# Moving projection products between stages of a hybrid decoder step: index tiles first, recurrent tiles into the sample attention

## The chip, the cores and the metric

The kernel runs on one core of a Trainium2 chip. A core has four engines that compute: PE (TensorE, the matrix engine), DVE (VectorE), ACT (ScalarE) and POOL (GpSimd). A fifth, SP (SyncE), issues most of the DMA transfers here. Each engine follows its own instruction stream, and the streams meet only at semaphores. The metric is device time in microseconds (us) of one execution.

## The reference

One inference step of a one-layer decoder for a prompt (256 tokens) and a sample group (8 sequences of 8 tokens), 320 tokens in all, width 2048. Cut to what matters here:

```python
f = rmsnorm(x, g_mix) @ w_in                 # 2048 -> 3328 recurrent + 4176 attention columns
q, k, v, iq, ik, iw = split(f[attention])    # 16 heads x 64; index queries, index keys, index weights
scores = sum_h relu(iq_h . ik) * iw_h        # for prompt and for samples (1024 cached index keys)
sel = top_k(scores)                          # 64 keys of 256 (prompt), 256 of 1032 (samples)
at = softmax(q . k[sel] / 8 + bias) @ v[sel] # samples: keys and values from paged caches
rw = rwkv7(token_shift(f[recurrent]))        # recurrent group, with state
x += concat(rw, at) @ w_out
x += cross_attention(rmsnorm(x))
x += moe(rmsnorm(x))                         # 32 experts, two per token
y = rmsnorm(x)
```

All arithmetic is in float32.

## The kernel before

The program is a row of stages; between two stages all engines meet at a barrier, and the stage's semaphores are cleared.

**The projection** `f` is made in 59 tiles of 128 columns for all 320 tokens. A tile is 16 products (one per 128 rows of `w_in`), and a product appears in the trace as two matmul records, since float32 takes two passes. `Projection.multiply` issues a given number of products, so a stage can put products between its own matmuls; `take` has ACT copy a finished tile out of PSUM; `load` has SP fetch the next chunk of weights (2 MB for two tiles) into one of two buffers, which needs the tiles of two chunks earlier to be finished. Tiles 0 to 32 are the attention columns (q, k, v, index queries, and last the index keys and weights), tiles 33 to 58 the recurrent ones.

**The stages around the change:**
- `project` norms the input and makes all 33 attention tiles. Meanwhile SP builds the bias tables through DRAM (`rev_d`, `tp_d`, `bs_d`) and fetches the samples' 64 pages of index keys. For each page `load_page` reads the page number into a register and issues one 32 KB transfer. SP asks for one weight chunk after each eight pages.
- `dsa_prepare` turns k and v, makes the prompt's index dots in 32 units, and selects on DVE; 112 products lie between.
- `sample_scores` makes the samples' index scores, with 64 products between.
- `dsa_prompt` is the prompt's attention in 16 units of two heads, with 8 products in each; DVE does the samples' selection (32 turns over 64 x 1088 scores) between the units. The last 112 products follow in one row.
- `sample_attention` takes the 8 samples in turn. For each, PE turns the key pages in 16 steps (L1545), makes the logits (L1530), turns the probabilities (L1574) and multiplies with the value pages (L1585). It holds no projection products.
- The recurrent part, the output projection, the cross attention and the routing follow, and then `experts`: 16 pairs of experts. Per pair PE does the hidden products (L2327, eight units of weights), the scatter of the pair before (L2341), the gather for the next pair (L2310) and the output products (L2369, four units). After the first four units, after the eighth and after the outputs PE waits for its own last matmul and then raises a semaphore (`h_made`, `y_made`) for ACT and DVE.

The order is written out by hand in each engine's stream. What an engine has in its stream behind a wait stays behind it, on SP as well.

Of the kernel before, what the change touches and what calls it, by code (L numbers as in the profile page):

```python
# [131 lines left out]
def build(nc, I, O, C):  # L132

    st = ExitStack()
    with st:
# [16 lines left out]
        with ExitStack() as tmp:  # L152
            al = lambda n, s, d=F32: tmp.enter_context(nc.sbuf_tensor(n, s, d))
            S = {"vt": al("vt", [P, 3, AT]), "cd": al("cd", [P, CONSTS["c_dsa"].shape[1]]), "qn": al("qn", [P, HP, SS]), "kn": al("kn", [P, HP, SS]),
                 "pti": al("pti", [1, DB * NPG], I32), "nms": al("nms", [SS, KEYS]), "ao": al("ao", [P, HP, TOK]), "ss": al("ss", [P, DB, RWT])}
            with ExitStack() as tmp1:
                al = lambda n, s, d=F32: tmp1.enter_context(nc.sbuf_tensor(n, s, d))
                S.update(ik2=al("ik2", [P, TOK]), ikw=al("ikw", [P, 3, 80]), nm=al("nm", [P, 2, SP_]), iqs=al("iqs", [P, DB, HP, 2, T]),
                         wts=al("wts", [P, 576]), fa=al("fa", [P, ATT, TOK]))
                S["ht"] = al("ht", [P, KT, TOK])  # L160
                S["ki"] = fr[:, 13:, :].rearrange("p n c -> p (n c)")[:, 0:DB * NPG * HD].rearrange("p (b n d) -> p b n d", b=DB, n=NPG)
                pj = Projection(nc, sems, bank, al("w", [P, 2, KT, PCH]), S["ht"], S["fa"], fr, I["w_in"][0].rearrange("(kt p) n -> p kt n", p=P))
                project(ph, I, C, pj, rev_d, tp_d, bs_d, S)
                sems.clear()
                dsa_prepare(ph, I, O, C, pj, S)
                sems.clear()
                with ExitStack() as tmp2:
                    S["sc"] = tmp2.enter_context(nc.sbuf_tensor("ssc", [SS, KEYS], F32))
                    sample_scores(ph, I, pj, S)
                    sems.clear()  # L170
                    dsa_prompt(ph, I, O, pj, tp_d, S)
                    sems.clear()
            sample_attention(ph, I, O, bs_d, ao_d, S)
            sems.clear()
# [123 lines left out]
AT_CHUNKS = ATC // PCH + 1  # L298
FILL_PREP, FILL_SCORES = 112, 64


class Projection:
# [4 lines left out]
    def __init__(self, nc, sems, bank, w, ht, fa, fr, win):  # L307
        self.bank, self.w, self.ht, self.fa, self.fr, self.win = bank, w, ht, fa, fr, win
# [5 lines left out]
    def chunk(self, n):  # L314
        return n // 2 if n < ATT else AT_CHUNKS + (n - ATT) // 2

    def last_tile(self, c):
        return min(2 * c + 1, ATT - 1) if c < AT_CHUNKS else ATT + 2 * (c - AT_CHUNKS) + 1

    def bank_no(self, n):  # L320
        if n < ATT:
            return n % 4
        if n < ATT + FILL_PREP // KT:
            return 6 + n % 2
        return 7 if n < ATT + (FILL_PREP + FILL_SCORES) // KT else 5 + 2 * (n % 2)

    def before(self, n):
        return max([m for m in range(n) if self.bank_no(m) == self.bank_no(n)], default=None)

    def load(self, sp, upto):  # L330
        while self.sp_at < upto:
            c = self.sp_at
            if c >= 2:
                sp.wait_ge(self.made, self.last_tile(c - 2) + 1)
            col = RWP + PCH * c if c < AT_CHUNKS else PCH * (c - AT_CHUNKS)
            width = 80 if c == AT_CHUNKS - 1 else PCH
# [3 lines left out]
    def multiply(self, e, count):  # L340
        for _ in range(count):
            n, k = divmod(self.pe_at, KT)
            c = self.chunk(n)
            j = n % 2 if n < ATT else (n - ATT) % 2
            width = 80 if n == ATT - 1 else P
            if k == 0:
                e.wait_ge(self.s_w[c % 2], 16 * (c // 2 + 1))
                if self.before(n) is not None:
                    e.wait_ge(self.taken, self.before(n) + 1)
            ins = e.matmul(self.bank[self.bank_no(n)][:width, 0:TOK], self.w[:, c % 2, k, j * P:j * P + width], self.ht[:, k, :],  # L350
# [5 lines left out]
    def take(self, a, upto):  # L356
        while self.act_at < min(upto, self.n):
            n = self.act_at
            width = 80 if n == ATT - 1 else P
            a.wait_ge(self.made, n + 1)  # L360
            a.activation(self.fa[:width, n, :] if n < ATT else self.fr[:, n - ATT, :], self.bank[self.bank_no(n)][:width, 0:TOK], ACT.Copy).then_inc(self.taken, 1)
# [3 lines left out]
def project(ph, I, C, pj, rev_d, tp_d, bs_d, S):  # L365
# [34 lines left out]
    with nc.Block() as block:  # L400
        @block.sync
        def _(sp):
# [26 lines left out]
            sp.wait_ge(s_pt, 16)  # L429
            for b in range(DB):  # L430
                for n in range(NPG):
                    load_page(sp, I, pti, ki[:, b, n, :], ci, NPG * b + n).then_inc(s_ki, 16)
                pj.load(sp, 6 + b)
            pj.load(sp, AT_CHUNKS + 2)
# [10 lines left out]
        def _(a):  # L445
# [6 lines left out]
            pj.take(a, ATT)  # L452
# [12 lines left out]
        def _(e):  # L465
# [17 lines left out]
            pj.multiply(e, KT * (ATT - 3))  # L483
# [575 lines left out]
def dsa_prepare(ph, I, O, C, pj, S):  # L1059
# [3 lines left out]
    fa, ik2, vt, ikw, nm, cd = S["fa"], S["ik2"], S["vt"], S["ikw"], S["nm"], S["cd"]  # L1063
    with ExitStack() as tmp:
        al = lambda n, s, d=F32: tmp.enter_context(nc.sbuf_tensor(n, s, d))
        ktok = al("ktok", [P, 2, AT])
        rl = al("rl", [P, 2, SP_])
        acc = al("acc", [P, 2, SP_])
        wk = al("wk", [P, 2, SP_])
        m8 = al("m8", [P, 8])  # L1070
        gt = al("gt", [P, SP_])
        eq = al("eq", [P, SP_])
        cum = al("cum", [P, SP_])
        ones = al("ones", [P, SP_])
        need = al("need", [P, 1])
        wsc = al("wsc", [P, 2, NH])
    s_ik = sem("ik_doubled")
    kt_made, kt_read, s_kv = sem("kv_turned"), sem("kv_read"), [sem(f"kv_out{t}") for t in range(3)]
    dot_made, relu_done, acc_done, dch, wt_made = sem("dots_made"), sem("relu_done"), sem("acc_done"), sem("sel_chain"), sem("wt_made")
    groups = []  # L1080
    for t, (t0, m) in enumerate(TILES):
        groups += [(t, t0, m, 8 + 4 * i, ktok, 4 * i) for i in range(2)] + [(t, t0, m, 16 + 4 * i, vt, 4 * i) for i in range(2)]
        groups.append((t, t0, m, None, ikw, 0))
    NG_ = len(groups)
    units = [(qt, h) for qt in range(2) for h in range(NH)]
    with nc.Block() as block:
        @block.sync
        def _(sp):
            for i in range(2):
                sp.dma_start(ik2[64 * i:64 * i + 64, :], fa[0:64, 32, :]).then_inc(s_ik, 16)  # L1090
            for t, (t0, m) in enumerate(TILES):
                sp.wait_ge(kt_read, 5 * t + 5)
                for src, n, w in ((ktok[:, t % 2, :], "k", AT), (vt[:, t, :], "v", AT), (ikw[:, t, :], "ik", HD)):
                    o_ = O[n + "_p"][0, 0] if t < 2 else O[n + "_s"][0]
                    if n != "ik":
                        o_ = o_.rearrange("s h d -> s (h d)") if t < 2 else o_.rearrange("b s h d -> (b s) (h d)")
                    elif t == 2:
                        o_ = o_.rearrange("b s d -> (b s) d")
                    sp.dma_start(o_[t0 % SP_:t0 % SP_ + m, :], src[:m, 0:w]).then_inc(s_kv[t], 16)
            pj.load(sp, AT_CHUNKS + 5)  # L1100
            for t in range(3):
                sp.wait_ge(s_kv[t], 48)

        @block.tensor
        def _(e):
            for g, (t, t0, m, c, dst, o) in enumerate(groups):
                if g >= 2:
                    e.wait_ge(kt_read, g - 1)
                if c is None:
                    ins = e.transpose(bank[g % 2][:m, 0:80], fa[:80, 32, t0:t0 + m], cw("ident")[:80, :80])  # L1110
                else:
                    for i in range(4):
                        ins = e.transpose(bank[g % 2][:m, i * P:(i + 1) * P], fa[:, c + i, t0:t0 + m], cw("ident"))
                ins.then_inc(kt_made, 1)
                if g == 0:
                    e.matmul(bank[5][:, 0:SS], cdw(cd, "reph")[64:80, :], fa[64:80, 32, SP_:], start=True, stop=True).then_inc(wt_made, 1)
                pj.multiply(e, 2)
            e.wait_ge(kt_read, NG_)
            e.wait_ge(s_ik, 32)
            for n, (qt, h) in enumerate(units):  # L1120
# [6 lines left out]
            pj.multiply(e, FILL_PREP - 2 * NG_ - len(units))  # L1127

        @block.scalar
        def _(a):  # L1130
            for g, (t, t0, m, c, dst, o) in enumerate(groups):
                a.wait_ge(kt_made, g + 1)
                w = 80 if c is None else 512
                if dst is ktok:
                    if t == 2:
                        a.wait_ge(s_kv[0], 48)
                    dst_ = ktok[:m, t % 2, o * P:o * P + w]
                else:
                    dst_ = dst[:m, t, o * P:o * P + w]
                a.activation(dst_, bank[g % 2][:m, 0:w], ACT.Copy).then_inc(kt_read, 1)  # L1140
                pj.take(a, ATT + (2 * g) // KT)
# [1314 lines left out]
```

## Time and profile before

| | us |
|---|---|
| median of three runs | 3114.4 (3112.52 to 3115.48) |
| the profiled execution | 3119.72 |
| its span, first to last instruction | 3117.9 |
| PE busy | 2759.2 (88% of the span) |
| DVE, ACT, POOL busy | 778.7, 440.7, 134.3 |
| mean granted TensorE clock | 0.922 of full speed |

The profiled execution took 5.3 us more than the median. Busy time of an engine is the time in which at least one of its instructions ran. An idle time is put down to what released the engine; a releaser "PEq" or "issue" means that the profile shows no data it waited for. The granted clock is a share of full speed: 1.0 is 2.4 GHz, about 0.5 is 1.2 GHz.

### The profile page before, as it was taken

Reading aid. Unit: us, or ns where it says so; the run is one execution under the profiler, and the core shown is the slowest. Engines: PE = TensorE matmul, PEld = TensorE weight load, DVE = VectorE, ACT = ScalarE, POOL = GpSimd, SP = SyncE. Lnnn points to the kernel's source line nnn. Section 1 sums busy time; section 2 is a strip of 40 time slices with the busy share of each in tenths; the row PEclk is TensorE's granted clock in tenths of the full one; section 3 lists DMA queues with packets and bytes.
Section 4 is the critical chain, followed back from the end, with each engine's and each line's share of the span. In section 5 each row is a group of like instructions: output and inputs, shape, how many; then the busy total and the mean of one; then the engine's idle time right before and its main releaser. Section 6 shows DMA issues by size and latency. Waiting matters only on the chain. (4 is left out here: it accounts for less than half of the span.)

```text
span 3117.9 us, 35762 instructions
## 1 busy us (share of the span) xinstructions
PE 2759.2 (88%) x14320; PEld 1568.5 (50%) x14320; DVE 778.7 (25%) x1357; ACT 440.7 (14%) x881; POOL 134.3 (4%) x108
## 2 busy tenths in 40 slices
PE   7999998988864888884999888999999999999996
PEld 5677565654432667662445555444444444444442
DVE  1000225804117355453100111111111111111113
ACT  2000212214432121210111220000000000000001
POOL 0000001200000222220000000000000000000000
PEclk9999999999976697895999975999999999999998
DMA  5543322448840010102522333999999888999994
GB/s 167 169 149 90 118 81 71 128 176 297 325 145 4 6 23 1 21 6 86 215 97 81 135 110 111 373 351 348 348 347 346 338 323 329 347 346 347 347 346 192
DMA packets 291811, 611.17 MB, mean 196 GB/s; under 512 B 37247, under 2 KB 104638, under 8 KB 273326
## 3 DMA queue, kind: packets, MB, share of 16 engines
q1 hardware_dynamic: 286557, 592.96, 52.0%
q10 hardware_dynamic: 4080, 14.19, 1.2%
q0 software_dynamic: 1056, 2.40, 0.5%
q8 instruction: 81, 1.33, 0.2%
q14 instruction: 37, 0.30, 0.0%
HBM read 599.08 MB, written 13.96 MB: 197 GB/s over the span
## 5 line engine op out<-in xcount | busy, mean ns | idle before, releaser
L350 PE MATMUL bank<-ht,w 128*128 128x320 f32 (+1 forms) x1888 | 536.8, 439 | 1.8 <-DMA w<-in_w_in 1.3
L2327 PE MATMUL bank<-wexp,fr 128*64 128x512 f32 x2048 | 459.8, 596 | 1.0 <-DVE fr L2242 0.9
L350 PEld LDWEIGHTS bank<-ht,w 128*128 128x128 f32 (+1 forms) x1888 | 353.5, 191 | 158.0 <-issue 19.0
L2327 PEld LDWEIGHTS bank<-wexp,fr 128*64 128x64 f32 x2048 | 171.7, 137 | 263.0 <-issue 262.0
L2310 PE MATMUL bank<-fr,hn 128*128 128x128 f32 (+1 forms) x1536 | 284.6, 318 | 11.4 <-DVE fr L2235 6.0
L2310 PEld LDWEIGHTS bank<-fr,hn 128*128 128x128 f32 (+1 forms) x1536 | 218.5, 196 | 87.7 <-issue 25.5
L2369 PE MATMUL bank<-wexp,fr 128*64 128x512 f32 x1024 | 223.3, 594 | 11.0 <-ACT fr L2292 11.0
L2252 DVE TENSOR_TENSOR x<-x,bank 128x512 f32<-128x512 f32 (+1 forms) x192 | 131.5, 685 | 274.2 <-PE bank L2341 274.2
L2341 PE MATMUL bank<-fr 128*128 128x512 f32 (+1 forms) x384 | 184.0, 619 | 6.5 <-PE bank L2327 4.7
L2369 PEld LDWEIGHTS bank<-wexp,fr 128*64 128x64 f32 x1024 | 72.1, 137 | 151.9 <-issue 137.1
L1798 PE MATMUL bank<-wmix,fr 128*128 128x512 f32 x256 | 112.8, 602 | 18.5 <-DMA wmix<-in_w_out 18.5
L2341 PEld LDWEIGHTS bank<-fr 128*128 128x128 f32 (+1 forms) x384 | 52.4, 171 | 137.3 <-DVE x L2252 109.2
L2242 DVE TENSOR_TENSOR fr<-bank,prm 128x512 f32<-128x512 f32 x64 | 44.3, 692 | 245.0 <-PE bank L2310 245.0
L1545 PE MATMUL bank<-cm,kp 128*128 128x128 f32 x512 | 75.4, 296 | 33.6 <-ACT ktr L1599 16.3
L2292 ACT ACTIVATE fr<-bank 128x512 f32<-128x512 f32 x16 | 9.6, 597 | 655.0 <-PE bank L2361 655.0
L1545 PEld LDWEIGHTS bank<-cm,kp 128*128 128x128 f32 x512 | 58.9, 149 | 64.6 <-issue 34.8
L1798 PEld LDWEIGHTS bank<-wmix,fr 128*128 128x128 f32 x256 | 49.1, 193 | 80.7 <-issue 61.2
L1599 ACT ACTIVATE ktr<-bank 128x512 f32<-128x512 f32 x128 | 70.3, 595 | 67.2 <-PE bank L1545 67.1
L1154 DVE MEMSET ones<- 128x256 f32 x1 | 0.3, 272 | 293.4 <-PEq L225 293.4
L739 POOL TENSOR_TENSOR bx<-tm,cm 128x1024 f32<-128x1024 f32 (+1 forms) x24 | 45.0, 1892 | 549.6 <-ACT tm L764 549.5
L2262 DVE TENSOR_TENSOR fr<-fr,gates 128x384 f32<-128x384 f32 x16 | 8.9, 558 | 239.0 <-PE bank L2317 239.0
L2270 DVE TENSOR_TENSOR fr<-fr,bank 128x512 f32<-128x512 f32 x16 | 11.0, 688 | 226.8 <-PEq L2331 226.8
(408 smaller groups left out, 2675.5 us busy)
## 6 DMA issues: line engine op xcount, KB each, us to landing
wexp<-in_w_e SPq DMA_DIRECT2D x384, 1024.0 KB, 11.9
w<-in_w_in SPq DMA_DIRECT2D x29, 2048.0 KB, 8.5
kp<-in_cache_k SPq DMA_DIRECT2D x64, 512.0 KB, 5.6
vp<-in_cache_v SPq DMA_DIRECT2D x64, 512.0 KB, 5.6
wmix<-in_w_out SPq DMA_DIRECT2D x3, 4096.0 KB, 13.3
wmix<-in_w_out SPq DMA_DIRECT2D x2, 2048.0 KB, 10.7
wmix<-in_w_ck SPq DMA_DIRECT2D x1, 4096.0 KB, 14.9
wmix<-in_w_cv SPq DMA_DIRECT2D x1, 4096.0 KB, 14.8
```

The source lines that it names most:

```text
L350: ins = e.matmul(self.bank[self.bank_no(n)][:width, 0:TOK], self.w[:, c % 2, k, j * P:j * P + width], self.ht[:, k, :], start=(k == 0), st ...
L739: g.tensor_tensor(dst[:m, p_, 0:E, :], tm[:m, p_, col, :].unsqueeze(1).to_broadcast([m, E, P]), em.to_broadcast([m, E, P]), ALU.mult).then ...
L1545: ins = e.transpose(bank[g % 2][:, n * P:(n + 1) * P], kp[:, 4 * i + n, hp * P:(hp + 1) * P], cw("ident"))
L1599: a.activation(ktr[:, g % 8, :], bank[g % 2][:, :], ACT.Copy).then_inc(ktr_read, 1)
L1798: ins = e.matmul(bank[n % 4][:m, :], lhs(k), w[:, c % 2, k, :], start=(k == 0), stop=(k == KT - 1))
L2242: v.tensor_tensor(xg[:, 4 * q:4 * q + 4, :], bank[6 + q % 2][:, :].rearrange("p (k s) -> p k s", k=4), pcol("g_ffn")[:, 4 * q:4 * q + 4].u ...
L2252: v.tensor_tensor(xs, xs, bank[6 + i % 2][:m, :], ALU.add).then_inc(sc_read, 1)
L2270: v.tensor_tensor(u2, u1, bank[1][:, :], ALU.mult).then_inc(u_done, 1)
L2310: ins = e.matmul(bank[6 + q % 2][:, (k % 4) * P:(k % 4 + 1) * P], hn[:m, t, k * P:(k + 1) * P], oh[:m, t, :], start=(t == 0), stop=(t == 2))
L2327: ins = e.matmul(half(bank[u // 4], a_), xg[:, kk, SLOTS * a_:SLOTS * a_ + SLOTS], w[:, u % RING, a_, DE * k:DE * k + DE], start=(kk == 0) ...
L2341: e.matmul(bank[6 + i % 2][:m, :], sg[:, t0:t0 + m], ys[:, CH * c:CH * c + CH], start=True, stop=True).then_inc(sc_made, 1)
L2369: ins = e.matmul(half(bank[2 + c], a_), ut[:, f, SLOTS * a_:SLOTS * a_ + SLOTS], w[:, u % RING, a_, CH * c:CH * c + CH], start=(f == 0), s ...
```

## The change

The attention tiles get another order: index keys and weights first (80 columns, a chunk of their own), then the index queries, k, v, and q. `project` makes the first nine tiles only. `dsa_prepare` and `sample_scores` become one stage, `dsa_select`, with the other 24 tiles (384 products) between and behind its steps, both selections on DVE, and the doubling of index keys on POOL instead of DVE; k and v are turned at its end. `dsa_prompt` keeps 96 recurrent products, six in a unit, and writes its output to DRAM at its end. The other 320 recurrent products move into `sample_attention`: one after each turn of a key group, four after each part of the turned probabilities, 14 between the two halves of the value products. There the value buffer holds four pages instead of eight: the second half is fetched when the first has been used. The token shift runs in seven groups of four tiles instead of four of eight, and the shifted rows leave at the end of the stage. In `experts`, ACT and DVE wait on `w_used`, which PE's matmuls raise, and PE's two waits for itself and the extra semaphores go.

```diff
 class Projection:
...
+        at_tiles = [32] + list(range(24, 32)) + list(range(8, 24)) + list(range(8))
...
+        self.cols = [(RWP + 4096, 80)] + [(RWP + P * i, PCH) for i in at_tiles[1::2]] + [(P * i, PCH) for i in range(0, RWT, 2)]
+        self.chunk = [0] + [1 + (n - 1) // 2 for n in range(1, ATT)] + [17 + (n - ATT) // 2 for n in range(ATT, self.n)]
...
 def project
...
             pj.load(sp, 4)
+            sp.wait_ge(s_pt, 16)
+            for b in range(DB):
+                for n in range(NPG):
+                    load_page(sp, I, pti, ki[:, b, n, :], ci, NPG * b + n).then_inc(s_ki, 16)
 
             sp.wait_ge(rv_read, 3)
             sp.dma_start(rev_d, rv).then_inc(s_rv, 16)
-            pj.load(sp, 5)
...
-                pj.load(sp, 6 + b)
-            pj.load(sp, AT_CHUNKS + 2)
+            pj.load(sp, 7)
...
-            pj.multiply(e, KT * (ATT - 3))
+            pj.multiply(e, KT * (K0 - 3))
...
+def dsa_select(ph, I, O, pj, S):
...
+            e.wait_ge(s_ik, 32)
+            e.wait_ge(ikw_read, 3)
+            for n, (qt, h) in enumerate(units):
...
+            pj.multiply(e, KT * (Q0 - tail))
+            e.wait_ge(pj.taken, Q0)
...
+                pj.multiply(e, 10)
+            pj.multiply(e, KT * ATT - pj.pe_at)
...
 def dsa_prompt
...
+            pj.load(sp, 19 + FILL_PROMPT // KT // 2)
+            sp.wait_ge(o_read, len(units))
+            sp.dma_start(ao_d[:, :, 0:SP_], ao[:, :, :]).then_inc(s_ao, 16)
+            sp.wait_ge(s_ao, 16)
...
 def sample_attention
...
+    FILL_TURN, FILL_P, FILL_O = 1, 4, 14
...
+                sp.wait_ge(o_half, b + 1)
+                values(b, 1)
+                pj.load(sp, first_chunk + (tiles_by(16 * FILL_TURN + FILL_B * (b + 1)) - first_tile) // 2)
+                if b + 1 < DB:
+                    sp.wait_ge(o_made, b + 1)
+                    values(b + 1, 0)
...
+                    if n % 4 == 0:
+                        e.wait_ge(pt_read, 3 * b + n // 4 + 1)
+                        if n < 8:
+                            e.wait_ge(s_v[n // 4], 64 * (b + 1))
...
+                    if n == 3:
+                        ins.then_inc(o_half, 1)
+                        fill(e, FILL_O)
...
 def experts
...
-                a.wait_ge(h_made, 2 * g + 1)
+                a.wait_ge(w_used, g * UNITS + (4 + RING))
...
-                e.wait_ge(w_used, g * UNITS + (u + 1 + RING))
-                e.sem_inc(h_made, 1)
...
-                e.wait_ge(w_used, g * UNITS + (UNITS + RING))
-                e.sem_inc(y_made, 1)
```

SP's stream in `project` before, from the weight chunks for tiles 4 to 7 (`w`) over the bias tables to the first page of index keys (`fr<-in_cache_idx_k`):

```order
L337 DMA w<-in_w_in 128x16x256 [waits f_made] x2
L420 DMA rev_d<-fr 16x1536 [waits rev_read]
L337 DMA w<-in_w_in 128x16x256 [waits f_made]
L423 DMA tp_d<-rev_d 2048x1x384 [waits rev_out]
L426 DMA bs_d<-rev_d 128x1x1024
L428 DMA bs_d<-rev_d 128x1x8 x8
L1349 TENSOR_LOAD pti [waits page_table_in]
L1349 ISA x2
L1350 ISA
L1350 DMA fr<-in_cache_idx_k 128x64
```

The same stream now, from the last of the 64 pages on, all of which stand directly behind the chunks for tiles 3 to 6:

```order
L1416 TENSOR_LOAD pti
L1416 ISA x2
L1417 ISA
L1417 DMA fr<-in_cache_idx_k 128x64
L410 DMA rev_d<-fr 16x1536 [waits rev_read]
L412 DMA tp_d<-rev_d 2048x1x384 [waits rev_out]
L415 DMA bs_d<-rev_d 128x1x1024
L417 DMA bs_d<-rev_d 128x1x8 x8
L324 DMA w<-in_w_in 128x16x256 [waits f_made] x3
```

The chunk for tiles 7 and 8 is the first of the three in the last row: 64 pages and all the bias tables have moved ahead of it.

PE's stream in `sample_attention` before, at the value products of the second sample (`vp` are the value pages, `som` the output to be turned):

```order
L1585 MATMUL bank<-vp,spt 32x256 [waits a_o_read,v_pages_in,a_p_taken]
L1585 MATMUL bank<-vp,spt 32x256 x31
L1585 MATMUL bank<-vt,spt 32x256 x4
L1589 MATMUL bank<-cm,som 128x128 [waits a_o_taken]
L1589 MATMUL bank<-cm,som 128x128
```

The same place now (`ht,w` are projection products):

```order
L1569 MATMUL bank<-vp,spt 32x256 [waits v_pages_in0,a_p_taken,a_o_read]
L1569 MATMUL bank<-vp,spt 32x256 x15
L337 MATMUL bank<-ht,w 128x320 x10
L337 MATMUL bank<-ht,w 128x320 [waits f_taken,win1_in]
L337 MATMUL bank<-ht,w 128x320 x3
L1569 MATMUL bank<-vp,spt 32x256 [waits v_pages_in1,a_p_taken]
L1569 MATMUL bank<-vp,spt 32x256 x15
L1569 MATMUL bank<-vts,spt 32x256 [waits a_p_taken]
```

Fourteen products have come between the halves, with a wait for a weight chunk (`win1_in`) inside them and one for the second four value pages (`v_pages_in1`) behind them.

## Rows read from the trace of the kernel before

**Rows 1.** Busy time by stretch: bounds, length, PE, PEld, DVE, ACT, POOL, clock, DMA share, GB/s.
```profile
29.00:320.00 291.00, 289.65 (x1062) 200.13 (x1062) 0.30 (x2) 15.74 (x35) 0.00 (x0) 0.99 0.44 131
...
497.00:608.00 111.00, 96.76 (x464) 62.77 (x464) 105.84 (x164) 29.60 (x103) 28.51 (x32) 0.97 0.34 105
...
671.00:910.00 239.00, 180.58 (x1611) 101.71 (x1611) 62.34 (x89) 98.84 (x211) 0.00 (x0) 0.91 0.78 289
...
757.30:783.00 25.70, 21.38 (x203) 11.87 (x203) 12.58 (x14) 12.18 (x26) 0.00 (x0) 1.00 0.90 329
...
886.00:910.00 24.00, 10.08 (x93) 5.36 (x85) 0.95 (x2) 4.50 (x15) 0.00 (x0) 0.64 0.49 175
```
**Rows 2.** Timeline, PE in `project`: start, length, instruction, count, idle before and releaser.
```profile
58.87 1.03 PE L482 MATMUL bank<-fr,rb 32*16 32x512 f32 x2
59.83 60.56 PE L350 MATMUL bank<-ht,w 128*128 128x320 f32 x224
121.66 198.38 PE L350 MATMUL bank<-ht,w 128*128 128x320 f32 x736 [1.27 <-DMA w<-in_w_in]
```
**Rows 3.** Timeline, transfers that SP issues in `project`: start, length of the issue.
```profile
86.39 1.87 SPq L423 DMA_DIRECT2D tp_d<-rev_d  x1
...
94.88 8.21 SPq L428 DMA_DIRECT2D bs_d<-rev_d  x8
104.38 8.34 SPq L1350 DMA_DIRECT2D fr<-in_cache_idx_k  x8
113.18 0.40 SPq L337 DMA_DIRECT2D w<-in_w_in  x1
```
**Rows 4.** Transfers by line: queue, count, size of each, median us from issue to landing.
```profile
w<-in_w_in SPq DMA_DIRECT2D x29, 2048.0 KB, 8.5
...
fr<-in_cache_idx_k SPq DMA_DIRECT2D x64, 32.0 KB, 2.6
...
out_y_p<-x SPq DMA_DIRECT2D x2, 1024.0 KB, 3.9
...
ao_d<-ao SPq DMA_DIRECT2D x1, 1024.0 KB, 10.0
...
ik<-fa SPq DMA_DIRECT2D x2, 80.0 KB, 6.2
...
rev_d<-fr SPq DMA_DIRECT2D x1, 96.0 KB, 9.4
```
**Rows 5.** Timeline, SP and PE in `sample_attention`.
```profile
671.13 8.47 SPq L1350 DMA_DIRECT2D kp<-in_cache_k  x8
...
680.30 4.27 PE L1545 MATMUL bank<-cm,kp 128*128 128x128 f32 x20 [8.77 <-DMA kp<-in_cache_k]
...
705.49 5.55 PE L1545 MATMUL bank<-cm,kp 128*128 128x128 f32 x24 [7.11 <-DMA kp<-in_cache_k]
...
882.11 3.66 PE L1585 MATMUL bank<-vp,spt 128*32 128x256 f32 x64 [0.36 <-ACT spt L1615]
...
900.91 6.07 PE L1585 MATMUL bank<-vp,spt 128*32 128x256 f32 x64 [8.40 <-issue]
```
**Rows 6.** Timeline, PE in `dsa_prompt`, the value products of one unit.
```profile
527.81 0.44 PE L1299 MATMUL bank<-pt,vt 128*64 128x128 f32 x4 [0.73 <-ACT pt L1244]
```
**Rows 7.** Waits of PE in `experts`: who for whom, us in total, times, longest.
```profile
PE bank L2317 <- PE bank L2369: 9.8, 15, 0.7
PE bank L2310 <- PE bank L2327: 5.4, 15, 0.4
PE bank L2341 <- PE bank L2327: 4.7, 15, 0.3
```
**Rows 8.** Timeline, PE in `experts`, from a hidden stretch to the gather.
```profile
2317.54 14.21 PE L2327 MATMUL bank<-wexp,fr 128*64 128x512 f32 x63
2332.12 16.97 PE L2310 MATMUL bank<-fr,hn 128*128 128x128 f32 x96 [0.36 <-PE bank L2327]
```
**Rows 9.** The page's costliest groups: line, form, count, busy, mean ns, idle before.
```profile
L2327 PE MATMUL bank<-wexp,fr 128*64 128x512 f32 x2048 | 459.8, 596 | 1.0 <-DVE fr L2242 0.9
```

More of the change, by code:

```diff
@@ L166, in build @@
                 sems.clear()
[L167 to L173, printed above, removed]
+                dsa_prompt(ph, I, O, pj, tp_d, ao_d, S)
+                sems.clear()
+            sample_attention(ph, I, O, pj, bs_d, ao_d, S)
@@ L342, in multiply @@
             n, k = divmod(self.pe_at, KT)
-            c = self.chunk(n)
-            j = n % 2 if n < ATT else (n - ATT) % 2
-            width = 80 if n == ATT - 1 else P
+            c, width = self.chunk[n], self.width[n]
+            j = P * (n - self.chunk.index(c))
             if k == 0:
                 e.wait_ge(self.s_w[c % 2], 16 * (c // 2 + 1))
-                if self.before(n) is not None:
-                    e.wait_ge(self.taken, self.before(n) + 1)
-            ins = e.matmul(self.bank[self.bank_no(n)][:width, 0:TOK], self.w[:, c % 2, k, j * P:j * P + width], self.ht[:, k, :],
+                same = [m for m in range(n) if self.bank_no[m] == self.bank_no[n]]
+                if same:
+                    e.wait_ge(self.taken, same[-1] + 1)
+            ins = e.matmul(self.bank[self.bank_no[n]][:width, 0:TOK], self.w[:, c % 2, k, j:j + width], self.ht[:, k, :],
                            start=(k == 0), stop=(k == KT - 1))
@@ L1080, in dsa_prepare @@
+    kd_done, kit_made, kit_read, sdot_made, srelu_done, sc_made, sc_read = [sem("s_" + n) for n in (
+        "dup", "ki_turned", "ki_taken", "dots", "relu", "scores", "scores_read")]
+    new_dots, new_relu, new_made = sem("s_new_dots"), sem("s_new_relu"), sem("s_new_scores")
     groups = []
     for t, (t0, m) in enumerate(TILES):
[L1082 to L1083 removed]
@@ L1101, in _ @@
+            pj.load(sp, 19)
             for t in range(3):
                 sp.wait_ge(s_kv[t], 48)
+        @block.gpsimd
+        def _(g):
+            for b in range(DB):
+                if b >= 2:
+                    g.wait_ge(kit_made, 2 * (b - 1))
+                g.tensor_copy(kd[:, b % 2, :, :, :], ki[:, b, :, :].unsqueeze(2).to_broadcast([P, NPG, 2, HD])).then_inc(kd_done, 1)
         @block.tensor
         def _(e):
[L1106 to L1117, printed above, removed]
@@ L1126, in _, with turn @@
                 pj.multiply(e, 1)
-            pj.multiply(e, FILL_PREP - 2 * NG_ - len(units))
+            e.wait_ge(relu_done, len(units))
+            e.wait_ge(iqs_ready, 1)
+            for b in range(DB):
+                ins = e.matmul(bank[4][:, SS * b:SS * b + SS], spread_q(b), ik2[:, SP_:], start=True, stop=True)
+            ins.then_inc(new_dots, 1)
+            def turn(b):
+                e.wait_ge(kd_done, b + 1)
+                for i in range(2):
+                    if b:
+                        e.wait_ge(kit_read, 2 * (b - 1) + i + 1)
+                    for n in range(4):
+                        ins = e.transpose(bank[i][:, n * P:(n + 1) * P], kd[:, b % 2, 4 * i + n, :, :].rearrange("p a d -> p (a d)"), cw("ident"))
+                    ins.then_inc(kit_made, 1)
@@ L1130, in _ @@
         def _(a):
[L1131 to L1141, printed above, removed]
+            for t, (t0, m) in enumerate(TILES):
+                a.wait_ge(ikw_made, t + 1)
+                a.activation(ikw[:m, t, :], bank[t][:m, 0:80], ACT.Copy).then_inc(ikw_read, 1)
@@ L1313, in _ @@
                     take(a, n - 1)
-                pj.take(a, first_tile + n // 2)
+                pj.take(a, ATT + 2 * n * fill // KT)
             take(a, len(units) - 1)
-            pj.take(a, pj.n)
+            pj.take(a, ATT + FILL_PROMPT // KT)
         @block.vector
         def _(v):
-            d = chain_of(v, dch)
-            turns_per_unit = top_turns(TOPK_S) // len(units)
-            def select(n, half):
-                for r in range(turns_per_unit * n + half, turns_per_unit * (n + 1), 2):
-                    top_turn(v, d, r, sc[:, :], wk, m8, TOPK_S, KEYS, SS)
-            d(v.memset(ones, 1.0))
             for n, (qt, hp) in enumerate(units):
@@ L1609, in _ @@
             for b in range(DB):
+                base = 16 * FILL_TURN + FILL_B * b
+                turns = 16 * FILL_TURN if b + 1 < DB else 0
                 if b + 1 < DB:
@@ L1625, in _ @@
                     exponent(b + 1)
+            pj.take(a, pj.n)
+            for g, (r0, k) in enumerate(SHG):
+                a.wait_ge(sho_turned, 3)
+                a.activation(shw[:k, g, :], bank[5][:k, g * P:(g + 1) * P], ACT.Copy).then_inc(sho_sb, 1)
         @block.vector
```

489 lines of the change are left out of this document (239 added, 250 removed).

## The prediction

> **What bounds the kernel now.** I read the busy table by stretch first [rows 1]. In the projection stretch PE is busy 289.65 of 291.0 us: this stage has nothing to win, and anything that makes PE wait there is paid in full. In the sample attention PE is busy 180.58 of 239.0 us, so 58.4 us are idle. This is the hole that the moved products could fill. A steady sample takes 25.7 us with 21.38 us of PE work, 4.3 us idle each; the rest of the hole is at its two ends: 8.77 and 7.11 us until key pages land, 8.40 us before the last values [rows 5]. Since PE is the bound nearly everywhere, moving a product from a full stage into a hole gains only as much idle time as it covers. A product costs 60.56 / 112 = 0.54 us [rows 2], so the 320 moved ones are 173 us of work against at most 58 us of hole: the sample attention must grow, and the question is what the idle time of the whole front part does.
>
> Then I read SP's timeline [rows 3], since in this change SP's stream in the projection is written in another order.
>
> **The change part by part.**
>
> *Index pages ahead of the bias tables, on SP.* The change leaves nine tiles in the projection: tile 0 alone in a chunk, then pairs. SP first asks for four chunks, tiles 0 to 6. It then issues all 64 page loads, the bias tables, and only then the chunk for tiles 7 and 8. Before, eight pages stood between two chunks, and even that showed: eight pages and the step to the next chunk took 113.18 - 104.38 = 8.80 us, 1.1 us a page, the chunk was issued at 113.18, and with the usual 8.5 us to landing it came at 121.7, where PE shows 1.27 us of waiting for it [rows 2 to 4].
>
> Now step by step. The fourth chunk needs tile 2, done at 58.87 [rows 2]. With its issue and the step to the first page (94.88 + 8.21 to 104.38, 1.3 us [rows 3]) pages start at about 60.6. 64 x 1.1 = 70.4: they end at 131. Then `rev_d` must land, since `tp_d` reads it: 9.4 us in the trace, where a 2 MB chunk went ahead of it, 2.6 us for a small transfer with none [rows 4]; I take 5, nearer to the small one, as nothing goes ahead of it now: 136. The tables' issue took from 86.39 to 103.09, 16.7 us [rows 3]: 152.7. The chunk lands 8.5 us later, at 161.2. PE makes a tile in 60.56 / 7 = 8.65 us, so tiles 3 to 6 end at 59.83 + 34.6 = 94.4. **PE then waits about 67 us.** Ends: 61 (pages at 8.34 / 8 = 1.04 us, `rev_d` 2.6), 73 (`rev_d` 9.4, the chunk 10.0 like the store that stood behind page loads). No other work of PE can cover this: its stream is in order, and the next tile needs the chunk.
>
> *The selection stage.* All 384 products are the same work at another place. Its first step, the index dots, now waits at once for the doubled index keys, which landed 6.2 us after issue [rows 4]; before, the turning of k and v with 30 products lay over that. Three small transposes remain over it: +4 (0 to 5). Both selections run on DVE in one row; the samples' one cost at most 105.84 us, DVE's whole busy time in the stretch that held it [rows 1]. It starts when the scores are done. From there PE has 160 + 120 + 8 products, 288 x 0.54 = 156 us: covered, cost nothing; without the cover up to 106 us.
>
> *The prompt stage.* Six products in a unit instead of eight, and DVE freed from selecting. PE waited 0.73 us in a typical unit for ACT, which was late because DVE was [rows 6]: with 14 such units 14 x 0.7 = 10 us back. The first bias transfer now stands behind a chunk issued at the end of the stage before (6.2 against 2.6 us [rows 4]): +4. Sum -6 (-10 to +4). At the end the output goes to DRAM and SP waits for it, behind the last chunk: 10.0 us for the same store when it stood behind pages, 3.9 for a store of 1 MB alone [rows 4]. I take 8 more than the barrier had before (+2 to +10).
>
> At both places I take a small transfer to land after a big one issued before it on the same queue, as the index keys did with 6.2 us. The Trainium skill (DMA: Bandwidth & Descriptors, Queues, rings and completion order) says that each DMA engine takes descriptors in ring order, but that completion is not first in, first out per issuing engine. By that a small store could land before the chunk, and the sum would be up to 10 us lower. The 6.2 us speak for waiting in order here.
>
> *The sample attention.* Gains: one product after each key turn covers most of the short waits for ACT; of 4.3 us a sample I take 2.9, over seven samples -20. The second wait for keys, 7.11 us, goes (only four value pages now stand ahead of these keys): -7. Costs: the second half of the values is fetched when the first has been used. Four pages took from 671.13 to 680.30, 9.2 us, from first issue to PE's start [rows 5]; with about 1 us for SP to see the semaphore and read the page number, 10. Fourteen products cover 7.6 of it: 2.5 us a sample, +18, and +2 more at the last sample, which has no products left. And the chunk for products 96 to 127 is requested behind the second value half of sample 1, when 86 products are done: 4 x 1.1 + 8.5 = 13 us against 10 x 0.54 = 5.4 us of cover; the same for products 224 on in sample 4 (12 products of cover). Beyond the value wait counted already some 6 us each: +12. Sum **+5** (-25, if all waits but these vanish, to +30, if every value wait is also 2 us longer). The shifted rows now leave at the end: one small transfer more, +3.
>
> *The experts.* PE waited for itself 9.8 + 5.4 + 4.7 = 20 us [rows 7]. This is the low end. The wait also kept the next matmul from starting in the shadow of the last: matmuls start every 14.21 / 64 = 0.22 us and last 0.60 [rows 8, 9], so a break costs its idle time plus 0.38. Three breaks in 15 pairs: 20 + 45 x 0.38 = 37, the high end. I take **-35**, since nothing else is late there: DVE, ACT and the weights show no other wait of PE at these places.
>
> **Sum.** 67 + 4 - 6 + 8 + 5 + 3 - 35 = **+46 us**. The profiled execution of before took 3119.7, so 3165.7 by it; it is 5.3 us above the median, so against the median 3114.4 + 46 = **3160**.
>
> **The rivals.**
>
> *A: the page loads don't hold the chunk back.* If a page cost SP only its issue, like the chunk's 0.40 us [rows 3], 64 of them end at 86, and the chunk lands at 86 + 5 + 16.7 + 8.5 = 116: PE waits 22 us instead of 67, the sum is +1, and the time 3115. Against it stand the eight pages at 8.34 us, in a stretch where SP waited for nothing else.
>
> *B: faster, because the products fill the whole hole.* If the sample attention takes only its work and the 173 us of products, all 58.4 us of idle time go. Then 67 + 4 - 6 + 8 + 3 - 35 - 58 = -17: 3097. It decides from 41 us of covered idle time on. For it: every engine but PE has room there. Against it: the value halves are a new wait in every sample, and the two ends of the stage (8.77, 8.40 us) hold no products.
>
> *C: slower still, by the clock.* After 8.40 us of idling the last sample's value products took 6.07 us instead of 3.66, and the granted clock of that stretch was 0.64 instead of 1.00 [rows 1, 5]. If each new value wait has this effect on the half that follows and on the turns behind it, 3 us in seven samples, and the long wait at the start a little too: +24, 3184. Against it: 2.5 us is far shorter than 8.40.
>
> *D: the change does not order SP as I read it.* SP's stream shows the 64 pages in one row, so little is left for this.
>
> **How the numbers follow.** The forecast (slower, 3135 to 3180) has 0.70, C 0.14, A 0.08 (half of it within 0.2%, a quarter to each side), B 0.06, anything else 0.02. A difference of about 0.2%, 6 us, is what a measurement of this kernel can tell from no change. Slower: 0.70 + 0.14 + 0.02 = 0.86; same 0.05; faster 0.09. The range leaves out A and B and reaches to C: 3130 to 3188.
>
> **What would show it.** In the profile after, PE should stand idle from about 94 to 161 us, released by the weight transfer, and SP should issue pages from 60 to 131. The index dots should wait some 4 us for DMA, the prompt stage should end with some 10 us of idle PE, each sample's value products should wait 2 to 3 us at the second half, and two projection products in the sample attention should wait for weights. In the experts PE's waits for itself should be gone and each of the 16 pairs should be about 2 us shorter. The prediction is wrong if the first wait is short, or if the sample attention grows by clearly less than the 173 us of its products.

## The result, and the profile after

The changed kernel takes **3207.1 us** (median of 4 runs, 3205.8 to 3208.9) against 3113.5 us on the same chip: a ratio of 1.0302 with a 95% interval of 1.0285 to 1.032. It is slower, as forecast, but by 93.6 us where 46 were forecast, and outside the range. The profiled execution spans 3204.0 us against 3117.9 before, 86.1 us more; the ledger below is made between these two.

SP's stream in `project` (timeline: start, length of the issues, count) answers to [rows 3]:

```profile
59.90 70.84 SPq L1417 DMA_DIRECT2D fr<-in_cache_idx_k  x64
130.79 0.43 SPq L410 DMA_DIRECT2D rev_d<-fr  x1
133.12 0.64 SPq L412 DMA_DIRECT2D tp_d<-rev_d  x1
...
136.32 8.59 SPq L417 DMA_DIRECT2D bs_d<-rev_d  x8
144.96 6.97 SPq L324 DMA_DIRECT2D w<-in_w_in  x2
```

PE's timeline around it and in the next stage, `dsa_select` (start, length, instruction, count, idle before and its releaser; L337 is a product, two records each, L1118 an index dot):

```profile
157.79 19.70 PE L337 MATMUL bank<-ht,w 128*128 128x320 f32 x64 [63.79 <-DMA w<-in_w_in]
180.06 0.40 PE L1109 MATMUL bank<-cm,fa 80*128 80x80 f32 x3 [2.57 <-PEq L222]
180.39 0.43 PE L1110 MATMUL bank<-fa,cd 16*128 16x64 f32 x2
187.77 0.79 PE L1118 MATMUL bank<-ik,fa 64*128 64x128 f32 x2 [6.95 <-DMA ik<-fa]
188.49 1.43 PE L337 MATMUL bank<-ht,w 128*128 128x320 f32 x2
189.85 0.79 PE L1118 MATMUL bank<-ik,fa 64*128 64x128 f32 x2
...
256.34 1.22 PE L1118 MATMUL bank<-ik,fa 64*128 64x256 f32 x2
257.49 1.43 PE L337 MATMUL bank<-ht,w 128*128 128x320 f32 x2
258.85 1.22 PE L1118 MATMUL bank<-ik,fa 64*128 64x256 f32 x2
...
261.23 3.51 PE L1123 MATMUL bank<-ik,iqs 128*128 128x64 f32 x16
```

The 63.79 us are the wait for the chunk that was forecast. What was not forecast is below it: a dot and a product take 2.08 us (187.77 to 189.85), and the 32 pairs, 16 with the wider dot, last from 187.77 to 261.23. The busy table by stretch (columns as in [rows 1]) tells why; the column behind POOL is the granted clock:

```profile
168.00:177.50 9.50, 9.49 (x36) 6.37 (x34) 0.00 (x0) 0.44 (x1) 0.00 (x0) 1.00 0.00 0
188.40:261.20 72.80, 72.80 (x127) 31.78 (x127) 15.35 (x37) 10.89 (x33) 0.00 (x0) 0.50 0.00 0
268.00:280.00 12.00, 12.00 (x57) 7.39 (x56) 11.13 (x33) 2.17 (x4) 2.08 (x2) 1.00 0.09 28
```

PE is busy without a gap for 72.8 us and has 0.50 of its clock, the lower level of 1.2 GHz. The clock was at 1.0 behind the long hole (168 to 177.5). It was still up behind the step of 2.57 us between the stages: the transposes there took 0.40 us, against 0.63 at the lower level in a run below. It went down in the wait of 6.95 us for the keys, and came back only during the scores. In the kernel before the same pairs stood in the midst of other work, at the full clock: 1.36 us for a product and a wide dot (384.20 to 385.56 below), where it is 2.51 now (256.34 to 258.85).

```profile
384.20 0.70 PE L1125 MATMUL bank<-ik,fa 64*128 64x256 f32 x2
384.82 0.81 PE L350 MATMUL bank<-ht,w 128*128 128x320 f32 x2
385.56 0.70 PE L1125 MATMUL bank<-ik,fa 64*128 64x256 f32 x2
```

For the sample attention, the waits of PE (who for whom: us in total, times, longest); they answer to [rows 5]:

```profile
PE bank L337 <- DMA w<-in_w_in: 19.8, 2, 10.1
PE bank L1569 <- DMA vp<-in_cache_v: 18.7, 6, 8.2
PE bank L1507 <- DVE qs L1633: 15.3, 1, 15.3
...
PE bank L1537 <- DMA kp<-in_cache_k: 5.3, 1, 5.3
...
PE bank L1537 <- ACT ktr L1592: 1.2, 1, 1.2
```

In the experts the waits of PE for itself [rows 7] are gone. Where there were 0.31 us (4.7 / 15 in [rows 7]) and 0.36 us [rows 8] of idle time before, the next line now starts 0.06 us before the last one's modelled end (2336.99 against 2323.10 + 13.95 = 2337.05):

```profile
2308.65 13.95 PE L2377 MATMUL bank<-wexp,fr 128*64 128x512 f32 x64 [0.69 <-ACT fr L2302]
2322.53 0.64 PE L2327 MATMUL bank<-cm,fr 128*128 128x128 f32 x3
2323.10 13.95 PE L2337 MATMUL bank<-wexp,fr 128*64 128x512 f32 x64
2336.99 10.98 PE L2349 MATMUL bank<-fr 128*128 128x512 f32 x23
```

**The ledger.** A stage runs from its first instruction on PE to that of the next one (before 29.08, 322.60, 497.12, 671.03, 922.70; after 28.33, 180.06, 502.80, 608.46, 1032.80). Since products moved between stages, each stage is taken less its products at 60.56 / 112 = 0.5407 us [rows 2] (528, 176, 240, 0 before; 144, 384, 96, 320 after).

| stage | before | after | difference | forecast |
|---|---|---|---|---|
| projection | 8.0 | 73.9 | +65.8 | +67 |
| selection and scores | 79.4 | 115.1 | **+35.8** | +4 |
| prompt | 44.1 | 53.8 | +9.6 | +2 |
| sample attention, rows out | 251.7 | 251.3 | -0.4 | +8 |
| between it and the router | | | 0.0 | 0 |
| experts | 1223.1 | 1199.1 | -24.0 | -35 |
| start of the projection | | | -0.7 | 0 |
| sum | | | +86.1 | +46 |

(Router: 1894.79 before, 2004.89 after, 110.1 later, as the first row behind the sample attention is.) The forecast is 40 us short of this sum. The selection makes 32 of them, the experts 11 and the prompt 8; the sample attention came out 8 better, the projection 1.

### The profile page after: what moved, and what is told of

Its sections match the earlier page's. It is cut to its first block and busy times, and to the rows that moved or that the text cites. A ratio compares the mean times of both kernels' runs of the same rounds, so it can differ in the third digit from the quotient of the medians.

```text
span 3204.0 us, 35680 instructions
## 1 busy us (share of the span) xinstructions
PE 2790.6 (87%) x14320; PEld 1570.4 (49%) x14320; DVE 780.0 (24%) x1380; ACT 445.4 (14%) x881; POOL 142.7 (4%) x116
## 3 DMA queue, kind: packets, MB, share of 16 engines
q8 instruction: 81, 1.33, 0.2%
## 5 line engine op out<-in xcount | busy, mean ns | idle before, releaser
L337 PE MATMUL bank<-ht,w 128*128 128x320 f32 (+1 forms) x1888 | 590.5, 456 | 84.1 <-DMA w<-in_w_in 83.6
L337 PEld LDWEIGHTS bank<-ht,w 128*128 128x128 f32 (+1 forms) x1888 | 350.9, 197 | 229.5 <-DMA w<-in_w_in 85.1
L2302 ACT ACTIVATE fr<-bank 128x512 f32<-128x512 f32 x16 | 9.6, 597 | 643.9 <-PE bank L2369 643.9
L2305 ACT ACTIVATE fr<-bank 128x512 f32<-128x512 f32 x64 | 33.0, 603 | 224.9 <-PE bank L2377 224.9
## 6 DMA issues: line engine op xcount, KB each, us to landing
wmix<-in_w_out SPq DMA_DIRECT2D x2, 2048.0 KB, 10.6
```

The lines of the kernel that those rows point to most:

```text
L337: ins = e.matmul(self.bank[self.bank_no[n]][:width, 0:TOK], self.w[:, c % 2, k, j:j + width], self.ht[:, k, :], start=(k == 0), stop=(k == ...
L2305: a.activation(ys[:, CH * c:CH * c + CH], bank[2 + c][:, :], ACT.Copy).then_inc(y_read, 1)
```

## Experiments

Theory: the selection stage lost most of its 36 us because the granted clock fell in the gap ahead of the first dot, and dots with one product between them do not bring it back. Rivals: that such a mixture can't run at the full clock at all; that the long hole in the projection lowered the clock; and, for the sum, that the 64 us hole came from the late chunk alone and not from SP's time. All intervals are ratios to the kernel before on the same chip; a per cent is 31 us. A gain over the changed kernel "by the ratios" is the difference of two such ratios, "by the spans" that of two profiled executions. The code shown is cut to the lines that matter: where products move, the numbers of tiles and banks move with them.

**The gap covered.** One tile of products stands ahead of the wait for the keys:

```
+            pj.multiply(e, KT)
             e.wait_ge(s_ik, 32)
             e.wait_ge(ikw_read, 3)
```

> The changed kernel with 16 products (one tile) made ahead of the wait for the doubled index keys instead of later; the number of products and all else as there. Theory (clock): it was the 6.95 us wait that let the granted clock fall to 0.50, and dots with one product between them, 73.5 us from the first dot to the scores, then ran at half speed. Covered, the wait goes (-7) and the dots run at the full clock (-37): about 3163 us instead of 3207, granted clock of the dots near 1.0. Rival (mixture): dots with a product between them can't hold the full clock whatever stood before them. Then the clock stays 0.50 and the time gains at most the 7 us of the wait: 3200 to 3209.

Measured: 3164.4 us, ratio 1.0162 (1.0133 to 1.019), 1.40% or 44 us less than the changed kernel. The tile ahead of the wait in the timeline, and the 32 pairs in the busy table:

```profile
180.83 0.40 PE L1109 MATMUL bank<-cm,fa 80*128 80x80 f32 x3 [2.57 <-PEq L222]
...
181.52 8.88 PE L337 MATMUL bank<-ht,w 128*128 128x320 f32 x32
...
190.30:230.40 40.10, 40.10 (x129) 19.00 (x129) 14.79 (x36) 11.22 (x34) 0.00 (x0) 1.00 0.17 53
```

40.1 us at clock 1.00 instead of 73.5 at 0.50. So the mixture does run at the full clock, and the hole of 64 us, which stands in this kernel too, did not prevent it.

**The gap left, the same products behind it.** The added line `pj.multiply(e, KT)` stands behind the two waits instead of ahead of them.

> The same 16 products, but right behind the wait and ahead of the first dot, so that PE still stands idle for the index keys. Theory (clock): the products one behind the other bring the clock back, as they did at 157.8 us within 10 us of the projection stream, and the dots then keep it. The wait stays, the dots run at full speed: 37 saved less some 4 for the products' start at half clock, about 3174 us. Rival 1 (only a stretch without any wait keeps the clock): no gain, 3205 to 3212. Rival 2 (mixture): the clock is 1.0 for the products and falls to 0.50 again in the dots, no gain either, and the granted clock by stretch tells it from rival 1.

Measured: 3170.1 us, ratio 1.0198 (1.0165 to 1.023). The timeline and the table:

```profile
182.18 0.64 PE L1109 MATMUL bank<-cm,fa 80*128 80x80 f32 x3 [2.57 <-PEq L222]
...
189.78 11.62 PE L337 MATMUL bank<-ht,w 128*128 128x320 f32 x32 [6.36 <-DMA ik<-fa]
201.34 0.49 PE L1119 MATMUL bank<-ik,fa 64*128 64x128 f32 x2
...
201.30:241.40 40.10, 40.10 (x129) 18.99 (x129) 14.79 (x36) 11.24 (x34) 0.00 (x0) 1.00 0.17 53
```

The wait is there, 6.36 us. The 16 products behind it take 11.62 us instead of 8.88 in the run above: they start at the lower level and end at the upper one, and the dots keep it. So a stretch with a wait in it can keep the clock. The medians of the two runs differ by 5.7 us, about the wait itself, though their intervals overlap. In both the pairs take 33.4 us less than in the changed kernel (40.1 against 73.5), and that part is the clock's.

**The wait gone, the step left.** The index keys are doubled in the projection stage already:

```
             sp.wait_ge(rv_read, 3)
+            sp.wait_ge(pj.taken, 1)
+            for i in range(2):
+                sp.dma_start(S["ik2"][64 * i:64 * i + 64, :], S["fa"][0:64, 32, :]).then_inc(s_ik, 16)
             sp.dma_start(rev_d, rv).then_inc(s_rv, 16)
```

> The changed kernel with the index keys doubled one stage earlier (the two transfers stand ahead of rev_d in the projection), so that the selection stage has no wait for them; products where they were. Between the last product of the projection and the first dot PE then stands idle only for the step between the stages, 2.57 us. Theory (a dip is enough, and dots don't lift the clock): if the 2.57 us alone lower the granted clock, it stays at 0.50 through the dots, and only the 7 us of the wait are won, 3200 us; the step ahead of the value products in the kernel before (2.56 us) showed half speed for about 5 us behind it. Rival (it took the longer wait): the clock stays near 1.0 and 44 us are won as in the run with products ahead, 3163 us.

Measured: 3203.4 us, ratio 1.0288 (1.0265 to 1.0311): as the theory had it.

```profile
180.94 0.63 PE L1111 MATMUL bank<-cm,fa 80*128 80x80 f32 x3 [2.68 <-PEq L222]
181.50 0.69 PE L1112 MATMUL bank<-fa,cd 16*128 16x64 f32 x2
182.12 0.79 PE L1119 MATMUL bank<-ik,fa 64*128 64x128 f32 x2
...
182.10:255.60 73.50, 73.50 (x130) 32.30 (x130) 16.25 (x39) 10.90 (x33) 0.84 (x1) 0.50 0.06 19
```

The 2.68 us between the stages were enough here, and the pairs then took 73.5 us at 0.50, though PE waited for nothing in them. All four executions lie between 3198.1 and 3208.3 us, so none of them won back the clock's 33 us. Such a step doesn't lower the clock every time: behind 2.57 us the transposes took 0.40 us in the changed kernel and in the run with products ahead, but 0.64 in the run with products behind. What decides it no run here shows. By the ratios the wait's removal is worth 4 us, with intervals that overlap, and the clock's loss about ten times that.

**Two products between two dots.** `pj.multiply(e, 2)` in place of 1, 32 products fewer later; the gap is as in the changed kernel.

> The changed kernel with two products between two dots instead of one (64 in this step, 32 fewer later), wait for the index keys as there. It asks whether the dots themselves or only the small share of products beside them kept the clock at 0.50. Theory (a mixture with more products lifts the clock): within some 10 us of the first dot the granted clock goes to 1.0, some 30 us less, 3175 us. Rival (dots of 64 rows between the products keep it down however many there are): 0.50 through all 32 dots, and 32 products more at half speed, 17 us, 3224 us.

Measured: 3169.7 us, ratio 1.0176 (1.0151 to 1.0201), 39 us less than the changed kernel by the ratios.

```profile
188.75 0.79 PE L1118 MATMUL bank<-ik,fa 64*128 64x128 f32 x2 [7.28 <-DMA ik<-fa]
189.48 2.50 PE L337 MATMUL bank<-ht,w 128*128 128x320 f32 x4
...
194.36 0.49 PE L1118 MATMUL bank<-ik,fa 64*128 64x128 f32 x2
194.78 1.34 PE L337 MATMUL bank<-ht,w 128*128 128x320 f32 x4
...
195.00:248.00 53.00, 53.00 (x177) 28.66 (x177) 14.35 (x34) 10.88 (x33) 0.00 (x0) 1.00 0.13 40
```

Behind a wait of 7.28 us the third dot already takes 0.49 us instead of 0.79, and the table shows a clock of 1.00 from 195 to 248. The dots do not hold the clock down; with one product each they only fail to raise it.

**The chunk between the pages.** To the order of SP:

```
                 for n in range(NPG):
                     load_page(...)
+                if b % 2:
+                    pj.load(sp, min(7, 5 + b // 2))
```

> The changed kernel with the chunk for tiles 7 and 8 requested behind the 16th index page, the next two behind the 32nd and 48th, instead of all three behind the bias tables. Theory (SP is the bound of this stage): PE no longer stands still at 94 us, but SP still needs until 145 us for pages, rev_d and tables, so PE is done at about 112 us and waits at the stage's end until about 153 instead of reaching it at 177.5: 25 us less, about 3182 us. Rival (the late chunk alone was the loss): the 64 us go entirely, 3143 us.

Measured: 3173.6 us, ratio 1.0196 (1.0168 to 1.0223), 33 us less by the ratios and 23 by the two spans.

```profile
57.80 51.95 PE L337 MATMUL bank<-ht,w 128*128 128x320 f32 x192
155.39 0.63 PE L1111 MATMUL bank<-cm,fa 80*128 80x80 f32 x3 [45.64 <-PEq L222]
```

PE makes its tiles without a wait and then stands idle for 45.6 us at the stage's end. The next stage starts at 155.39 instead of 180.06, 24.7 us earlier (and the keys' wait is 1.5 instead of 6.95 us). The bound of this stage is SP: it has issued the 64 pages and the tables by 148.5 us here, where three chunks stand between them, and by 144.9 in the changed kernel.

**SP's stream mended.** Tables ahead of the pages, 24 pages with the chunks between them in the projection, 40 in `dsa_select` behind the index stores, with a semaphore for each sample's eight.

> The changed kernel with SP's stream of the projection mended and nothing else: bias tables ahead of the pages, chunks between them, 24 pages in the projection and 40 in the selection stage. Theory: PE waits for no chunk, the selection starts at about 117 us instead of 180, the dots still run at half clock; 63 us less, 3144 us. Rival (the clock fell because of the long hole): the dots run at full speed too, 3107 us. Second rival (40 pages in the selection stage hold chunks back there): 3160 to 3185.

Measured: 3133.9 us, ratio 1.0054 (1.0034 to 1.0073), 2.5% or 77 us less. PE's first wait in the selection is now for the end of the projection, 5.62 us, at 115.74:

```profile
115.74 0.64 PE L1117 MATMUL bank<-cm,fa 80*128 80x80 f32 x3 [5.62 <-PEq L222]
...
120.80:194.30 73.50, 73.45 (x128) 32.30 (x129) 15.35 (x37) 10.89 (x33) 0.00 (x0) 0.50 0.15 40
```

The hole is gone, the selection starts 64.3 us earlier, and the pairs still take 73.5 us at 0.50: the long hole was not what lowered the clock. 67 of the 77 us lie ahead of the scores (194.31 against 261.23); the traces place the remaining 6 of their own 73 us in no single stage.

**Weights earlier in the sample attention.** A chunk is requested as soon as its buffer is free: between the halves of the keys, and behind the first value half.

```
+                    if b >= 2 and i == 0:
+                        chunks(16 * FILL_TURN + FILL_B * (b - 2) + 8 * FILL_TURN)
...
+                    chunks(16 * FILL_TURN + FILL_B * (b + 1))
```

> The changed kernel with the chunks of the sample attention requested as soon as their buffer is free (between the two halves of the keys, and behind the first value half), instead of only behind the second value half. Theory: the two waits for weights, 10.09 and 9.72 us, go: 20 us less, 3187 us. Rival (SP is the bound there): a chunk ahead of keys or values makes these late, and half or more of the 20 us comes back as waits for kp or vp: 3197 to 3207.

Measured: 3184.7 us, ratio 1.0228 (1.0211 to 1.0246), 23 us less by the ratios and 17 by the spans. The waits for weights are gone; 4.7 of their 19.8 us came back as waits for values (18.7 before):

```profile
PE bank L1575 <- DMA vp<-in_cache_v: 23.4, 8, 9.3
```

**The store ahead of the chunk.** Two statements change places at the end of `dsa_prompt`.

> The changed kernel with the store of the prompt's output issued ahead of the last chunk of the prompt stage instead of behind it. Theory (the queue works in order): the store lands in about 4 us instead of 10.5, the step to the sample attention comes 6 to 7 us earlier, 3200 us. Rival (the store waits for its own bytes, not for the chunk): landing stays near 10 us, no change.

Measured: 3201.1 us, ratio 1.0289 (1.027 to 1.0307). The interval meets that of the changed kernel, so the time alone does not settle it; the transfer rows do (of the changed kernel first, then of this one):

```profile
ao_d<-aop SPq DMA_DIRECT2D x1, 1024.0 KB, 10.5
```

```profile
ao_d<-aop SPq DMA_DIRECT2D x1, 1024.0 KB, 5.6
```

4.9 us less, where 6 to 7 were expected.

**The experts alone**, on the kernel before.

> The kernel before with nothing but the experts of the changed kernel. Theory (idle time only): what the self-waits cost is the 20 us that PE stood idle for them plus little, 24 us as between the two traces: 3113.5 - 24 = 3089 us, 71.66 us for a pair instead of 73.20. Rival (shadow, as in the prediction): 35 to 38 us, 3076 to 3079. Second rival: the 24 us of the changed kernel came from something ahead of the experts: 3108 to 3113.

Measured: 3094.6 us, ratio 0.9936 (0.9914 to 0.9958), that is 13 to 27 us less. From the router's row (1899.6) to the end it takes 1199.8 us against 1223.1 before: 23.3. The idle time was the cost; the "shadow" of the prediction was not.

**All of it mended.**

> The changed kernel with all of it mended: bias tables ahead of the index pages, 24 of the pages in the projection with the chunks between them and 40 in the selection stage; 16 products ahead of the wait for the index keys; the prompt's output stored in two halves, ahead of the chunk; chunks early in the sample attention; 3 instead of 4 products behind each turn of probabilities there, 17 instead of 14 in the middle of the values. Theory (the terms add): 64 (hole) + 44 (clock) + 9 (store) + 20 (weights) + 7 (value waits) less than 3207: 3063 us, faster than the kernel before by 1.6% and than the experts alone by 0.8%. Rival (SP has too little time in the selection stage for 40 pages and chunks): a wait for index pages or weights of 20 to 40 us, 3083 to 3103.

Measured: **3057.8 us**, ratio 0.982 (0.9803 to 0.9838), the fastest of all these kernels. The separate gains by the ratios (77 for the stream, 44 for the clock, 23 for the weights, 4 for the store) sum to 148 us; this run gained 150. It also moves products from the turned probabilities to the middle of the value products, which was not run alone (7 us expected), and each ratio is good to some 6 us. Within that the gains add.

```profile
28.00:112.00 84.00, 82.90 (x294) 54.04 (x294) 0.45 (x2) 5.69 (x12) 0.00 (x0) 0.98 0.53 154
...
118.02 10.54 PE L337 MATMUL bank<-ht,w 128*128 128x320 f32 x32
128.49 0.48 PE L1127 MATMUL bank<-ik,fa 64*128 64x128 f32 x2
```

PE is busy for 82.90 of 84 us of the projection. The 16 products bring the clock up as in the run with products behind, and the first dot takes 0.48 us, as at the full clock in the run with products ahead.

## Why the prediction was right in sign and wrong in size

*The stall in the projection: right.* The pages took 70.84 us (70.4 forecast), the chunk was issued at 144.96 (152.7 forecast, since `rev_d` needed 2.3 us instead of 5 and the tables 11.8 instead of 16.7), the wait was 63.8 (67). The close number is in part luck: the chunk was issued 7.7 us earlier than forecast, but landed 12.8 us behind its issue instead of 8.5. The run with the chunk between the pages adds what the step left out: it was SP's time that bound the stage, so moving the chunk alone returns 25 us of the 64 by the traces.

*The index keys: the step that failed.* "Three small transposes remain over it: +4" priced the wait alone; it took 6.95 us, above the stated 0 to 5. The step did not ask what the gap does to the work behind it. The 32 pairs were counted as "the same work at another place", at their duration at the full clock; they cost 73.5 us instead of 40.1, 33.4 us for which the sum has no term. With the wait that makes 40.4 us; the stage lost 35.8 in the ledger, so some 5 us were won elsewhere in it, which the rows do not split up. Rival C was this very mechanism, but looked for it at the value waits of the sample attention and at the long wait. Behind the long wait the clock came back by itself (1.00 from 168 on). At the value waits C happened in part: behind waits of 2.72 and 2.80 us the second half took 3.58 and 2.69 us instead of the 1.93 of the first half, and 3.64 behind the last one of 8.25; behind those of 1.47 to 1.78 us it took 1.93. In these rows that is some 4 us, not 24.

```profile
684.54 3.58 PE L1569 MATMUL bank<-vp,spt 128*32 128x256 f32 x32 [2.72 <-DMA vp<-in_cache_v]
```

A row of the kernel before could have warned of it. Behind the same step between stages, 2.56 us, its first work ran at half speed:

```profile
322.60 1.08 PE L1113 MATMUL bank<-cm,fa 128*128 128x128 f32 x4 [2.56 <-PEq L225]
...
329.26 0.60 PE L1113 MATMUL bank<-cm,fa 128*128 128x128 f32 x4
```

Four transposes took 1.08 us and, 7 us later, 0.60: there two products stood behind each four transposes, and the clock came back. The change removed these turns from that place and put the thin mixture there. That a mixture may fail to lift the clock could not be read from this trace; that the work behind such a gap may begin at half speed could.

*The experts: sign right, size 11 us off.* The term was 20 us of idle time plus 45 x 0.38 for matmuls that start in the shadow of the last. Two matmuls of one line start 0.22 us apart and last 0.60; at a border between two lines the next one starts only 0.06 us before the modelled end. A pair of experts fell from 73.20 to 71.66 us: 1.33 of idle time and three times 0.07. The forecast took one line's overlap for that of a border.

*The prompt stage: 8 us off.* The store and the step cost 12.9 us more than the step before (15.3 against 2.4), of which some 2.5 are DVE's clearing and filling of `qs`, for which PE now waits first; the store makes about the +10 that stood as an upper bound. The gain inside the stage was 3 us instead of 6: the waits for ACT's `pt` went from 9.5 to 0.3 us, as forecast, but those for POOL's `lg` rose from 4.7 to 9.5, where 4 were forecast for the bias transfer. Of these 4.8 us only 1.1 lie at the first unit, where POOL waits for that transfer.

The prediction weighed that a store may land ahead of an earlier transfer, on the Trainium skill (DMA: Bandwidth & Descriptors, Queues, rings and completion order). The trace does not bear that out for these two: the 2 MB chunk, issued at 592.6 us, landed 8.7 us later, and the store, issued at 593.5, 10.5 us later, so behind it. Issued ahead of the chunk it took 5.6.

*The sample attention: 8 us better.* Value waits without the last, which was there before (18.7 - 8.2 = 10.5), and weights (19.8) sum to 30 us; 32 were forecast (18 + 2 + 12), with less on the weights and more on the values than measured. Against them stand the waits for key pages, 15.9 to 5.3 us, 10.6 less where 7 were forecast, and the short ones that the forecast put at 20 us less: for ACT's key copies alone 16.3 to 1.2, with those around the logits and probabilities 25.4 to 1.2, or 24 less. So the gains were undersold by some 8 us. The stage grew by its products and nothing else: the hole of 58 us was used and dug again by two other waits. The run with earlier weights shows that some 20 us of it can be had.

*D, A and B* did not occur: SP issued 64 pages in one row, and almost no idle time was covered net (PE idle between the bounds of the ledger: 71.1 us in the stage before, 69.3 after).

## What to carry to other kernels

Price a gap by what runs behind it, not by its length: read the granted clock of the first work behind each step, and put dense matmuls there before thin or mixed ones. When a stream is put in another order, add up the issuing queue's own time first, since moving one request in a full queue can move most of the wait to the stage's end. Idle time that moved work should fill counts only if the work's own transfers have a place in the queue.

## What was not expected of the hardware

The granted clock fell behind 2.68 us of idle time at a step between two stages in one run and stayed up behind 2.57 us in another. Once down, there or in the wait of 6.95 us, it stayed at 0.50 for 73.5 us in which PE was busy throughout, with one dot (64 rows, 128 or 256 columns) to each product. The same pairs kept a clock of 1.00 when dense products stood ahead of them, with or without a gap of 6.4 us before those; with two products to a dot the clock rose within 6 us. Why the one mixture lifts it and the other doesn't was not tried further and stays open. The Trainium skill (TensorE: Matmul & The Clock Gate, HAM oscillation — how this bites in real kernels) warns of idle gaps between bursts of matmuls; here the gap only began the loss, which went on for 73.5 us of work without a gap.
